# A hybrid decoder step in float32: attention weights turned in pairs of steps, every fourth slot

## The chip, the cores and the metric

The kernel runs on one core of a Trainium2 chip. The metric is the device time of one execution in microseconds (us), taken as the median of several runs. The engines are TensorE (PE, its weight load apart as PEld), VectorE (DVE), ScalarE (ACT), GpSimd (POOL) and SyncE (SP, which here only issues DMAs).

## The reference, cut to what matters

One layer of a Hymba-style decoder: a root-mean-square norm, one input projection for two groups of eight heads of 64 columns, stick-breaking attention for the one group and dilated ALiBi attention for the other, a norm of each head, a gate, and an output projection. It is run for 1024 new prompt tokens and for 8 sequences of 8 tokens with a cache.

```
def stick_breaking(q, k, v, q_pos, bias):
    z = einsum('bqhd,bshd->bhqs', q, k) * (HEAD_DIM ** -0.5) + bias
    mask = s_pos < q_pos
    log_keep = where(mask, log_sigmoid(-z), 0.0)
    log_remain = cumsum(later(log_keep), axis=3, reverse=True)
    a = where(mask, exp(log_sigmoid(z) + log_remain), 0.0)
    return einsum('bhqs,bshd->bqhd', a, v)

def dilated_prompt(q, k, v, slopes, window, dilation):   # for (128,1), (512,4), (2048,16)
    s = einsum('brnqhd,brnkhd->brnhqk', qb, kk) * (HEAD_DIM ** -0.5) - slopes * steps * dilation
    lse = logsumexp(where(valid, s, -inf)); p = exp(s - lse)
    return einsum('brnhqk,brnkhd->brnqhd', p, vv), lse   # combined by their denominators

def gated_branch(o, g, norm_w):
    return (o * rsqrt(mean(o * o) + eps)) * norm_w * silu(g)

y = x + rmsnorm(concat(gated_branch(o_sb, g_sb), gated_branch(o_dl, g_dl)) @ w_out, post_w)
```

## The kernel before

The engines' programs are written out by hand, each as one queue, and meet at semaphores. The prompt's work is cut into eight phases. Phases 1, 3, 5, 7 do the stick-breaking attention of one pair of heads each, phases 2, 4, 6, 8 the dilated attention of one pair. While a phase finishes the attention of its pair, PE also projects the queries, keys, values and gates of a later pair and computes scores for it, so that PE has other matmuls between the dependent ones. A phase 0 projects for the first pair, and a tail behind phase 8 does the sample tokens and the last output tiles.

A phase has 40 slots, two for each of 20 steps. A step (h, g, c) is the attention weights of one head h, two blocks of 128 query rows (g) and a stretch of keys c; 384 or 512 columns. For step k the program does four things. `turn_rows` (T, L845) turns the three or four 128x128 blocks of weights on PE into one of two PSUM banks. ACT's `high_part` (L1185) copies that bank rounded into `split`, and DVE's `low_part` (L1533) writes what the rounding lost; it counts `low_set`. `values` (V, L865 and L866) multiplies both parts by the values into `o_bank`. Each fourth stretch of steps ends in a fold, which adds `o_bank` to `head_t` (copied by ACT at L1136, added by DVE at L1493). Before the change T of step k stands at the start of slot 2k, and V of step k at the end of slot 2k+3, so that V of the last step, V19, falls into slot 1 of the next phase.

In between stand the score pieces (L830; DVE copies them out at L1557 or L1567; ACT and POOL take exponential, logarithm and difference, L1201 to L1208 and L1838; DVE scans them in stick-breaking phases, L1582), the projection units (three matmuls each for high and low parts, L733 to L735; the gates are evacuated at L1451 and L1452 by DVE and taken through L1104, L1106, L1128 by ACT), and small groups: TV0 to TV2 turn new values (L773; ACT evacuates at L1114 to L1119, DVE at L1457 counts `tv_set`), M0 and M1 take the head means (L766). The projection units are spread over the slots by a cost per slot, so that the cost of turns and values shifts units between neighbouring slots.

Turns and small groups use the same two PSUM banks in alternation, in the order that `turn_order` lists. An item may start when the item two places before it has left its bank:

```
            def bank_free(ph, name, before_name, at):
...
                what, j = TURNS[name][at - 2]
                if what == "T":
                    pe.wait_ge(low_set, NSTEPS * (ph - 1) + j + 1)
...
                elif what == "TV":
                    pe.wait_ge(tv_set, 3 * ph + j + 1)
```

Values of a step whose `o_bank` half was last used by another fold wait for that fold (`folded`). All four queues that take part, PE, ACT, DVE and POOL, run strictly in the order written. SP's queue loads weights ahead, stores the new rows, and near the end of phase 7 loads the pages of the cache and the output weights `wo_raw`.

## Time and profile before

| what | value |
|---|---|
| median of 3 runs | 845.02 us (844.65 to 845.57) |
| the profiled execution's own time | 846.25 us |
| its span in the trace | 844.4 us |
| start of phases 1 to 8 on PE | 81.2, 161.6, 241.5, 321.9, 401.8, 482.2, 562.1, 633.5 us |
| start of the tail | 692.8 us |
| busy: PE, DVE, ACT, POOL | 806.1, 571.6, 466.8, 304.5 us |

The span is the time from the first to the last instruction in the trace of one execution. Busy time counts an engine's instructions without its waits. In a row of a timeline the brackets give the idle time just ahead of the instruction and what ended it; "L845" is a line of the program.

### The profile page before, as it was taken

Reading aid. Unit: us, or ns where it says so; the run is one execution under the profiler, and the core shown is the slowest. Engines: PE = TensorE matmul, PEld = TensorE weight load, DVE = VectorE, ACT = ScalarE, POOL = GpSimd, SP = SyncE. Lnnn points to the kernel's source line nnn. Section 1 sums busy time; section 2 is a strip of 40 time slices with the busy share of each in tenths; the row PEclk is TensorE's granted clock in tenths of the full one; section 3 lists DMA queues with packets and bytes.
Section 4 is the critical chain, followed back from the end, with each engine's and each line's share of the span. In section 5 each row is a group of like instructions: output and inputs, shape, how many; then the busy total and the mean of one; then the engine's idle time right before and its main releaser. Section 6 shows DMA issues by size and latency. Waiting matters only on the chain.

```text
span 844.4 us, 15337 instructions
## 1 busy us (share of the span) xinstructions
PE 806.1 (95%) x5567; PEld 706.7 (84%) x5567; DVE 571.6 (68%) x1168; ACT 466.8 (55%) x918; POOL 304.5 (36%) x250
## 2 busy tenths in 40 slices
PE   7999999999999999999999999999989688999997
PEld 5888898999978999998899999988978576777775
DVE  5657897676868877767787676768887674323433
ACT  7526665544676654446676544666666774444432
POOL 1326455221445522224554322344620453223221
PEclk9999999999999999999999999999999799999999
DMA  9231122212312221332131213221213945786621
GB/s 270 48 106 52 45 58 58 71 46 82 119 34 48 80 77 36 78 97 70 42 86 36 70 42 97 83 81 33 71 52 94 324 155 161 220 249 207 205 75 50
DMA packets 140095, 82.50 MB, mean 98 GB/s; under 512 B 44403, under 2 KB 134259, under 8 KB 139764
## 3 DMA queue, kind: packets, MB, share of 16 engines
q1 hardware_dynamic: 138356, 68.94, 28.5%
q10 hardware_dynamic: 1664, 12.58, 4.5%
q8 instruction: 44, 0.72, 0.4%
q14 instruction: 31, 0.25, 0.1%
HBM read 64.46 MB, written 25.43 MB: 106 GB/s over the span
## 4 chain that ended last, share of the span: by engine, by line
PE 71%; ACT 8%; issue 6%; DVE 6%; SPq 4%; DMA 2%; POOL 2%; DVEq 0%; ACTq 0%; POOLq 0%
PE proj_bank L733 13%; PE proj_bank L735 11%; PE proj_bank L734 11%; PE sc_bank L994 9%; PE sc_bank L830 6%; PE sc_bank L845 5%; PE o_bank L866 3%; PE o_bank L865 3%; SPq L603 2%; PE sc_bank L766 2%; DVE work L1582 2%; PE o_bank L928 2%; POOL work L1838 2%; PE proj_bank L872 1%; PE sc_bank L1038 1%
## 5 line engine op out<-in xcount | busy, mean ns | idle before, releaser
L733 PE MATMUL proj_bank<-h_hi,w_hi 128*128 128x384 f32 (+1 forms) x768 | 278.1, 362 | 0.9 <-DVE gated L1452 0.9
L735 PE MATMUL proj_bank<-h_hi,w_lo 128*128 128x384 f32 (+1 forms) x768 | 251.3, 327 | 0.0
L734 PE MATMUL proj_bank<-h_lo,w_hi 128*128 128x384 f32 (+1 forms) x768 | 250.9, 327 | 0.0
L733 PEld LDWEIGHTS proj_bank<-h_hi,w_hi 128*128 128x128 f32 x768 | 144.6, 188 | 25.6 <-issue 21.3
L1533 DVE TENSOR_TENSOR split<-sc_bank,split 128x512 fp32r<-128x512 f32 (+1 forms) x160 | 101.2, 632 | 85.9 <-ACT split L1185 84.9
L1185 ACT ACTIVATE split<-sc_bank 128x512 fp32r<-128x512 f32 (+1 forms) x160 | 87.6, 547 | 115.2 <-PE sc_bank L845 114.4
L1838 POOL TENSOR_TENSOR work<-work 128x896 f32<-128x896 f32 (+7 forms) x64 | 94.8, 1484 | 148.2 <-DVE work L1582 145.9
L734 PEld LDWEIGHTS proj_bank<-h_lo,w_hi 128*128 128x128 f32 x768 | 145.0, 189 | 3.6 <-issue 3.6
L735 PEld LDWEIGHTS proj_bank<-h_hi,w_lo 128*128 128x128 f32 x768 | 144.2, 188 | 0.0
L1812 POOL CAST w_hi<-w_raw 128x512 fp32r<-128x512 f32 x64 | 43.2, 675 | 179.5 <-PE proj_bank L735 89.4
L1582 DVE TENSOR_TENSOR_SCAN work<-work 128x896 f32<-128x896 f32 (+7 forms) x64 | 96.7, 1511 | 16.0 <-ACT work L1203 16.0
L845 PE MATMUL sc_bank<-consts,work 128*128 128x128 f32 x576 | 91.8, 278 | 4.2 <-DVE split L1533 4.2
L1814 POOL TENSOR_TENSOR w_lo<-w_raw,w_hi 128x512 fp32r<-128x512 f32 x64 | 89.8, 1403 | 5.1
L865 PE MATMUL o_bank<-split,v_st 128*128 128x256 f32 x320 | 81.6, 277 | 5.0 <-DVE split L1533 3.8
L866 PE MATMUL o_bank<-split,v_st 128*128 128x256 f32 x320 | 79.9, 283 | 0.0
L845 PEld LDWEIGHTS sc_bank<-consts,work 128*128 128x128 f32 x576 | 64.9, 141 | 5.0 <-issue 4.8
L865 PEld LDWEIGHTS o_bank<-split,v_st 128*128 128x128 f32 x320 | 61.1, 191 | 8.7 <-DVE split L1533 3.3
L1208 ACT ACTIVATE work<-work 128x896 f32<-128x896 f32 (+7 forms) x64 | 42.6, 678 | 36.4 <-POOL work L1838 36.4
L866 PEld LDWEIGHTS o_bank<-split,v_st 128*128 128x128 f32 x320 | 61.2, 191 | 0.3
L1201 ACT ACTIVATE work<-work 128x896 f32<-128x896 f32 (+7 forms) x64 | 43.5, 679 | 21.8 <-POOL work L1838 12.9
L1567 DVE CUSTOM_DVE_ANT_0 work<-sc_bank,tables 128x512 f32<-128x512 f32 (+3 forms) x96 | 49.1, 551 | 5.7 <-PE sc_bank L830 5.0
L830 PE MATMUL sc_bank<-k_hi,q_hi 64*128 64x512 f32 (+1 forms) x192 | 42.5, 432 | 9.3 <-DVE small L1567 5.7
(169 smaller groups left out, 1358.2 us busy)
## 6 DMA issues: line engine op xcount, KB each, us to landing
w_raw<-in_w_in_dram SPq DMA_DIRECT2D x64, 256.0 KB, 2.8
work<-in_x_prompt_dram SPq DMA_DIRECT2D x8, 512.0 KB, 7.9
tables<-in_c_prompt_table_dram ACTq DMA_DIRECT2D x8, 512.0 KB, 4.1
out_dram<-in_cache_k_dil_dram ACTq DMA_DIRECT2D x8, 512.0 KB, 4.0
out_dram<-in_cache_v_dil_dram ACTq DMA_DIRECT2D x8, 512.0 KB, 4.4
kc<-in_cache_k_sb_dram SPq DMA_DIRECT2D x64, 64.0 KB, 1.9
vc<-in_cache_v_sb_dram SPq DMA_DIRECT2D x64, 64.0 KB
wo_raw<-in_w_out_dram SPq DMA_DIRECT2D x8, 512.0 KB, 7.3
```

What stands on the lines that cost most here:

```text
L733: mm(o, w_hi[s][:, k, :], h_hi[:, k, c0:c0 + n_all], start=(k == 0), stop=False)
L734: mm(o, w_hi[s][:, k, :], h_lo[:, k, c0:c0 + n_all], start=False, stop=False)
L735: last = mm(o, w_lo[s][:, k, :], h_hi[:, k, c0:c0 + n_all], start=False, stop=(k == NK - 1))
L830: last = mm(sc_bank[:, h, at:at + cols], q[br][rows, qq], k[br][rows, kk], start=(x == 0), stop=(x == 2))
L845: last = mm(bank[:, P * x:P * x + P], work[:, ROW_OFF[h, n] + P * kb:ROW_OFF[h, n] + P * kb + P], ident, start=True, stop=True, is_transpo ...
L865: mm(o, st, a_hi[:, k % 2, at], start=(c == 0 and x == 0), stop=False, skip_group_check=True)
L866: last = mm(o, st, a_lo[:, k % 2, at], start=False, stop=(c == g and x == 1), skip_group_check=True)
L1185: av(a_hi[:, k % 2, 0:n], turn_bank(name, ("T", k), odd)[:, 0:n], ACT.Copy).then_inc(high_set, 1)
L1533: ve.tensor_tensor(a_lo[:, k % 2, 0:n], turn_bank(name, ("T", k), odd)[:, 0:n], a_hi[:, k % 2, 0:n].bitcast(F32), ALU.subtract).then_inc(l ...
L1582: ve.tensor_tensor_scan(back, back, back, 0.0, ALU.add, ALU.max).then_inc(sb_sum, 1)
L1814: gp.tensor_tensor(w_lo[t % 2][:, ks, :], w_raw[:, h], w_hi[t % 2][:, ks, :].bitcast(F32), ALU.subtract)\
L1838: gp.tensor_tensor(row_tile(r), row_tile(r), sums[:, r % 2, 0:P * (ROWS[r][1] + 1)], ALU.subtract)\
```

## The change

Turns are now written in pairs. T of steps 2m and 2m+1 both stand at the start of slot 4m, V of step 2m at the end of slot 4m+2, and V of step 2m+1 at the end of slot 4m+3. V19 thus stands in slot 39 of its own phase, and neither slot 1 of the next phase nor the place behind the loop of phase 8 holds values. The ACT and DVE programs follow with the high and low parts in pairs. The folds move to slots that follow the new places of the values (slots 23, 28, 39 and 40 on ACT in place of 24, 30 and so on, one later on DVE). The cost per slot, which spreads the projection units, counts the turns and values at their new places.

```diff
--- before.py
+++ after.py
@@ -101,8 +101,9 @@
 STEP_END = {(h, g): STEPS.index((h, g, g)) + 1 for h in range(2) for g in range(4)}
 FOLD_OF = [(0, 1), (1, 1), (0, 0), (1, 0)]
 
-FOLD_LATE = {0: 2, 2: 3}
+FOLD_LATE = {0: 2, 1: 3}
 FOLD_END = [STEP_END[(h, 2 * c)] for h, c in FOLD_OF]
+FOLD_AT = [2 * end + end % 2 for end in FOLD_END]
 
 
 ROW_OFF = {}
@@ -157,6 +158,16 @@
     return 512 if c < g else 384
 
 
+def turned_at(s):
+
+    return (s // 2, s // 2 + 1) if s % 4 == 0 else ()
+
+
+def valued_at(s):
+
+    return (s // 2 - 1,) if s % 4 == 2 else (s // 2,) if s % 4 == 3 else ()
+
+
 def unit_cost(u):
 
     if u is None:
@@ -173,10 +184,10 @@
     for _, p in pieces_at(s):
         cost += 3 * piece_columns(p) + (0 if p == JOINED else 300)
     if not first:
-        if s % 2 == 0:
-            cost += 260 * (step_columns(s // 2) // P)
-        if s % 2 == 1:
-            cost += 2 * step_columns((s // 2 - 1) % NSTEPS)
+        for k in turned_at(s):
+            cost += 260 * (step_columns(k) // P)
+        for k in valued_at(s):
+            cost += 2 * step_columns(k)
     return cost
 
 
@@ -214,8 +225,8 @@
 
     out = []
     for s in range(NS):
-        if name != "first" and s % 2 == 0:
-            out.append(("T", s // 2))
+        if name != "first":
+            out += [("T", k) for k in turned_at(s)]
         out += [u[0] for u in SHARE[name][s] if u and u[0][0] not in TILE]
         if name == "last" and s == LAST_MEAN:
             out.append(("M", 2))
@@ -956,16 +967,14 @@
 
                 ph, br = phase_of(kind, i), 0 if kind == "sb" else 1
                 for s in range(first, NS):
-                    if first == 0 and s % 2 == 0:
-                        turn_rows(ph, s // 2, units, units_before, 1 - br)
+                    for k in turned_at(s) if first == 0 else ():
+                        turn_rows(ph, k, units, units_before, 1 - br)
                     for off, p in pieces_at(s):
                         if lead if off else not first:
                             score(*row_of(kind, i, off), p)
                     project(ph, SHARE[units][s], units, units_before, 1 - br)
-                    if first == 0 and s >= 3 and s % 2 == 1:
-                        values(ph, br, s // 2 - 1)
-                    if s == 1 and ph >= 2:
-                        values(ph - 1, 1 - br, NSTEPS - 1)
+                    for k in valued_at(s) if first == 0 else ():
+                        values(ph, br, k)
                     if units == "last" and s in FIRST_KEYS:
                         turn_keys(0, FIRST_KEYS[s])
                     if units == "last" and s == 33:
@@ -974,9 +983,6 @@
                         small_group(ph, "M", 2, units, units_before, 1 - br)
                     if units == "last" and s in FIRST_OUT:
                         first_output(*FIRST_OUT[s])
-                if units == "last":
-                    values(ph, br, NSTEPS - 1)
-
             attention("dl", -1, "first", None, first=LEAD_FROM)
             attention("sb", 0, "main", "first")
             attention("dl", 0, "main", "main")
@@ -1273,8 +1279,8 @@
                 ph = phase_of(kind, i)
                 now, then = projections(kind, i, units, units_before)
                 for s in range(first, NS):
-                    if first == 0 and s % 2 == 0:
-                        high_part(ph - 1, s // 2, units, int(kind == "sb"))
+                    for k in turned_at(s) if first == 0 else ():
+                        high_part(ph - 1, k, units, int(kind == "sb"))
                     for off, r in rows_at(s, 1):
                         if not (last if off else first):
                             soften(*row_of(kind, i, off), r)
@@ -1287,7 +1293,7 @@
                     if ph >= 2 and s in FOLD_LATE:
                         fold(ph - 1, FOLD_LATE[s])
                     for f in range(2):
-                        if first == 0 and s == 2 * FOLD_END[f] + 2:
+                        if first == 0 and s == FOLD_AT[f]:
                             fold(ph, f)
                     if last and s in HIGH_AT:
                         if HIGH_AT[s] == 0:
@@ -1655,8 +1661,8 @@
                 if first == 0:
                     gate_of[0] = (1, mix(0, i + 3)) if kind == "sb" else (0, mix(0, i))
                 for s in range(first, NS):
-                    if first == 0 and s % 2 == 0:
-                        low_part(ph - 1, s // 2, units, int(kind == "sb"))
+                    for k in turned_at(s) if first == 0 else ():
+                        low_part(ph - 1, k, units, int(kind == "sb"))
                     for off, p in pieces_at(s):
                         if not (last if off else first):
                             copy_scores(*row_of(kind, i, off), p)
@@ -1669,7 +1675,7 @@
                     if ph >= 2 and s - 1 in FOLD_LATE:
                         fold(ph - 1, FOLD_LATE[s - 1])
                     for f in range(2):
-                        if first == 0 and s == 2 * FOLD_END[f] + 3:
+                        if first == 0 and s == FOLD_AT[f] + 1:
                             fold(ph, f)
                     if last and s in (31, 33):
                         late_weight(6 if s == 31 else 7)
```

Line numbers of the changed program are higher by 11 in PE's part and by 6 in those of ACT and DVE. PE's queue near the end of phase 2, before: the values of step 17 and the turns of step 19 behind a projection (T18 stands some 20 rows further ahead, behind V16, and waits for `low_set`).

```order
L733 MATMUL proj_bank<-h_hi,w_hi1 128x320 [waits big_free]
L734 MATMUL proj_bank<-h_lo,w_hi1 128x320
L735 MATMUL proj_bank<-h_hi,w_lo1 128x320
L865 MATMUL o_bank<-split,v_st1 128x256 [waits low_set]
L866 MATMUL o_bank<-split,v_st1 128x256
L865 MATMUL o_bank<-split,v_st1 128x128
L866 MATMUL o_bank<-split,v_st1 128x128
L845 MATMUL sc_bank<-consts,work 128x128 [waits tv_set,probable1]
L845 MATMUL sc_bank<-consts,work 128x128 x2
L733 MATMUL proj_bank<-h_hi,w_hi1 128x320
```

The same place in the changed program:

```order
L876 MATMUL o_bank<-split,v_st1 128x256 [waits low_set]
L877 MATMUL o_bank<-split,v_st1 128x256
L876 MATMUL o_bank<-split,v_st1 128x128
L877 MATMUL o_bank<-split,v_st1 128x128
L856 MATMUL sc_bank<-consts,work 128x128 [waits low_set,probable1]
L856 MATMUL sc_bank<-consts,work 128x128 x2
L856 MATMUL sc_bank<-consts,work 128x128 [waits tv_set,probable1]
L856 MATMUL sc_bank<-consts,work 128x128 x2
L744 MATMUL proj_bank<-h_hi,w_hi1 128x384
```

The turns of step 19 have moved up directly behind those of step 18, and both stand behind the values of step 17; the wait for `tv_set` moved with them, ahead of a slot of projections and the scores.

ACT's queue at the same place, before, from the gate's exponential to the difference's (L1185 is the high part of step 17, L1119 evacuates TV2):

```order
L1104 ACTIVATE turn<-turn 128x384 [waits gate_min,big_done]
L1106 ACTIVATE turn<-turn,one_c 128x384 [waits gate_act]
L1185 ACTIVATE split<-sc_bank 128x384 [waits summed,turned]
L1201 ACTIVATE work<-work 128x1024 [waits sb_diff,copied]
L1203 ACTIVATE work<-work,one_c 128x1024 [waits sb_exp]
L1128 ACTIVATE turn<-turn 128x384 [waits gate_act]
L1114 ACTIVATE stage<-sc_bank 128x256 [waits stage_out1,small_done]
L1116 ACTIVATE stage<-sc_bank 64x128
L1119 ACTIVATE v_st0<-sc_bank 128x2x2x64
L1208 ACTIVATE work<-work 128x1024 [waits sb_diff]
```

In the changed program (L1191 are the high parts of steps 16 and 17, L1125 evacuates TV2):

```order
L1191 ACTIVATE split<-sc_bank 128x384 [waits summed,turned]
L1207 ACTIVATE work<-work 128x1024 [waits sb_diff,copied]
L1209 ACTIVATE work<-work,one_c 128x1024 [waits sb_exp]
L1151 DMA out_9_dram<-in_cache_v_dil_dram 16x8192
L1110 ACTIVATE turn<-turn 128x384 [waits gate_min,big_done]
L1112 ACTIVATE turn<-turn,one_c 128x384 [waits gate_act]
L1207 ACTIVATE work<-work 128x1024 [waits sb_diff,copied]
L1209 ACTIVATE work<-work,one_c 128x1024 [waits sb_exp]
L1134 ACTIVATE turn<-turn 128x384 [waits gate_act]
L1120 ACTIVATE stage<-sc_bank 128x256 [waits stage_out1,small_done]
L1122 ACTIVATE stage<-sc_bank 64x128
L1125 ACTIVATE v_st0<-sc_bank 128x2x2x64
```

The high part of step 17 has moved from between the gate's logarithm and the second pair of exponential and logarithm to the place ahead of the first such pair.

DVE's queue at the start of phase 3, before (L1533 are low parts, L1493 is the fold of the phase before):

```order
L1533 TENSOR_TENSOR split<-sc_bank,split 128x512 [waits high_set]
L1557 TENSOR_SCALAR work<-sc_bank,small 128x128 [waits scored]
L1559 SCALAR_TENSOR_TENSOR work<-sc_bank,small,mask_t 128x128
L1557 TENSOR_SCALAR work<-sc_bank,small 128x128 [waits scored]
L1559 SCALAR_TENSOR_TENSOR work<-sc_bank,small,mask_t 128x128
L1477 TENSOR_TENSOR gated<-gated,turn 128x256 [waits big_free,gate_act]
L1493 TENSOR_TENSOR head_t<-o_bank,head_t 64x512 [waits fold_hi]
L1533 TENSOR_TENSOR split<-sc_bank,split 128x512 [waits high_set]
```

In the changed program:

```order
L1539 TENSOR_TENSOR split<-sc_bank,split 128x512 [waits high_set] x2
L1563 TENSOR_SCALAR work<-sc_bank,small 128x128 [waits scored]
L1565 SCALAR_TENSOR_TENSOR work<-sc_bank,small,mask_t 128x128
L1563 TENSOR_SCALAR work<-sc_bank,small 128x128 [waits scored]
L1565 SCALAR_TENSOR_TENSOR work<-sc_bank,small,mask_t 128x128
L1483 TENSOR_TENSOR gated<-gated,turn 128x256 [waits big_free,gate_act]
L1499 TENSOR_TENSOR head_t<-o_bank,head_t 64x512 [waits fold_hi] x2
```

Two low parts now stand together ahead of the score copies, and two folds follow where one low part stood behind the first fold.

## Rows read from the trace of the kernel before

**Rows 1.** The page's busy times: engine, busy us, share of the span, instructions
```profile
PE 806.1 (95%) x5567; PEld 706.7 (84%) x5567; DVE 571.6 (68%) x1168; ACT 466.8 (55%) x918; POOL 304.5 (36%) x250
```

**Rows 2.** Phase 2: stretch, length, busy per engine, PE's granted clock, DMA share, GB/s
```profile
161.60:241.50 79.90, 78.50 (x528) 71.93 (x527) 57.92 (x128) 42.22 (x83) 25.95 (x21) 1.00 0.27 74
```

**Rows 3.** PE's timeline, end of phase 2: start, duration, instruction, [idle before, releaser]
```profile
228.43 0.51 PE L845 MATMUL sc_bank<-consts,work 128*128 128x128 f32 x3
228.78 0.49 PE L773 MATMUL sc_bank<-consts,turn 128*128 128x128 f32 x3
229.02 0.42 PE L733 MATMUL proj_bank<-h_hi,w_hi 128*128 128x384 f32 x1
229.28 0.34 PE L734 MATMUL proj_bank<-h_lo,w_hi 128*128 128x384 f32 x1
229.46 0.34 PE L735 MATMUL proj_bank<-h_hi,w_lo 128*128 128x384 f32 x1
...
232.09 0.28 PE L866 MATMUL o_bank<-split,v_st 128*128 128x256 f32 x1
233.76 0.52 PE L845 MATMUL sc_bank<-consts,work 128*128 128x128 f32 x3 [1.40 <-DVE split L1533]
```

**Rows 4.** ACT's timeline in the same stretch
```profile
231.48 0.53 ACT L1104 ACTIVATE turn<-turn 128x384 f32<-128x384 f32 x1 [2.95 <-DVE turn L1451]
...
232.56 0.47 ACT L1185 ACTIVATE split<-sc_bank 128x384 fp32r<-128x384 f32 x1
232.93 1.05 ACT L1201 ACTIVATE work<-work 128x1024 f32<-128x1024 f32 x1
...
235.90 0.37 ACT L1119 ACTIVATE v_st<-sc_bank 128x256 fp32r<-128x256 f32 x1
```

**Rows 5.** DVE's timeline, end of phase 2 and start of phase 3
```profile
228.56 2.37 DVE L1582 TENSOR_TENSOR_SCAN work<-work 128x1024 f32<-128x1024 f32 x1 [1.44 <-ACT work L1203]
...
236.37 0.42 DVE L1457 TENSOR_TENSOR v_st<-sc_bank,v_st 128x256 fp32r<-128x256 f32 x1 [2.75 <-ACT v_st L1119]
...
248.92 0.67 DVE L1493 TENSOR_TENSOR head_t<-o_bank,head_t 64x512 f32<-64x512 f32 x1
```

**Rows 6.** PE's timeline, start of phase 3
```profile
247.69 1.13 PE L766 MATMUL sc_bank<-mean_t,consts 128*128 128x512 f32 x2 [0.28 <-DVE split L1533]
...
249.70 0.35 PE L865 MATMUL o_bank<-split,v_st 128*128 128x256 f32 x1 [0.35 <-issue]
...
260.93 0.34 PE L830 MATMUL sc_bank<-k_hi,q_hi 64*128 64x128 f32 x2 [0.84 <-DVE work L1557]
```

**Rows 7.** PE's timeline, two sets of turns late in phase 3
```profile
306.45 0.60 PE L845 MATMUL sc_bank<-consts,work 128*128 128x128 f32 x4
...
314.20 0.49 PE L845 MATMUL sc_bank<-consts,work 128*128 128x128 f32 x3
```

**Rows 8.** DVE's timeline in the same stretch
```profile
308.58 0.69 DVE L1533 TENSOR_TENSOR split<-sc_bank,split 128x512 fp32r<-128x512 f32 x1
...
314.78 0.42 DVE L1457 TENSOR_TENSOR v_st<-sc_bank,v_st 128x256 fp32r<-128x256 f32 x1 [1.75 <-ACT v_st L1119]
```

**Rows 9.** PE's timeline, late in phase 7 and at the end of phase 8
```profile
625.43 0.55 PE L773 MATMUL sc_bank<-consts,turn 128*128 128x128 f32 x3 [0.84 <-DVE split L1533]
...
692.32 0.39 PE L865 MATMUL o_bank<-split,v_st 128*128 128x256 f32 x1 [0.45 <-DVE split L1533]
```

**Rows 10.** SP's DMA queue: start, duration, transfer
```profile
627.06 0.65 SPq L538 DMA_DIRECT2D out_dram<-stage  x1
```

**Rows 11.** ACT's timeline in phase 8
```profile
664.87 1.06 ACT L1269 ACTIVATE wo_hi<-wo_raw 128x1024 fp32r<-128x1024 f32 x1 [4.64 <-DMA wo_raw<-in_w_out_dram]
```

**Rows 12.** Three stretches of phase 8 and the tail, columns as in rows 2
```profile
664.00:674.00 10.00, 5.44 (x27) 5.22 (x28) 6.57 (x24) 9.13 (x20) 7.93 (x6) 0.50 1.04 405
712.90:715.00 2.10, 0.16 (x1) 0.00 (x0) 1.65 (x4) 1.88 (x6) 2.01 (x2) 1.00 0.47 135
715.00:718.50 3.50, 3.38 (x11) 2.83 (x12) 2.05 (x5) 0.60 (x1) 1.74 (x1) 0.51 0.61 166
```

## The prediction

> **What bounds the kernel now.** I read the share of busy time per engine first, then a table by phase, then PE's timeline around every gap, and last the timelines of the engine that each gap names. PE is busy 806 of 844 us [rows 1], and in a phase such as 161.6 to 241.5 us it lacks 1.4 of 79.9 [rows 2]. So PE's own work sets the time, and a change of order can only move PE's few waits. They lie in three places: where a dilated phase ends and a stick-breaking one begins (2 to 3, 4 to 5, 6 to 7), where phase 7 hands over to phase 8, and in phase 8 and the tail.
>
> **The change on PE's own work: nothing.** It turns and multiplies the same blocks. Would two turns in a row be cheaper than two apart? Three turns, followed by the three of a small group, take 0.35 us (228.43 to 228.78); those three, followed by a projection, take 0.24 us, and the projection's first matmul takes 0.26 us instead of 0.18 [rows 3], so 0.32 in all. A turn costs 0.11 to 0.12 us whatever follows. The bound for 80 pairs is 0.03 us each way, 2.4 us in all; I take zero, since 0.35 holds a change of tile that a pair lacks.
>
> **In the middle of a phase: nothing.** A turn at 306.45 has its low part done at 309.27 (308.58 + 0.69) [rows 7, 8], 2.8 us later. In the changed kernel the values of the first turn of a pair come two slots later, some 4 us, and those of the second three. The second turn's evacuation stands behind the first's (0.5 us on ACT, 0.7 on DVE), which still fits. The price if this cover were gone is a rival below.
>
> **End of a dilated phase (three times).** The turns use two banks by turns, and each waits for the item two places before it in the order T15 TV1 T16 T17 TV2 T18 T19. That order is unchanged, but T19 now stands directly behind T18, in slot 36 instead of 38. In the row of before, T18 waits 1.40 us idle for T17's low part, from 232.2 to 233.76 with the drain, 1.56 us [rows 3]. This wait goes: T17 is turned two slots sooner, right behind T16. But T19 waits for TV2's evacuation, which ends on DVE at 236.79 [rows 5]. In the new order ACT still has everything ahead of it that it had: the gate's exponential waits for DVE's copy behind the scan at 228.56, then the exponential and logarithm of 1024 columns, then the evacuation at 235.90 [rows 4, 5]. T17's high part (232.56, 0.47 us) goes ahead of the first exponential, which delays the scan by as much as it frees behind it. So the set time stays near 236.8. PE wants T19 at about 233.3: 232.2, plus values V17 0.4 and T18 0.35, plus 0.4 that T15 waits earlier for TV0's bank. The wait is 3.5 us in place of 1.56, **+1.95**. Bounds: 2.7, if T17's high part frees its 0.47 us and the chain behind the scan catches up 0.3 more, to 4.2, if T15 does not wait and the scan comes 0.3 later. Behind T19 on PE's queue stand the scores and projections of slots 36 to 39 and the next phase's first pair, so all of these move with it, and the engines that evacuate them.
>
> **Start of the stick-breaking phase behind it (three times).** V0 stands one slot earlier (slot 2 instead of 3) and waits for the fold of the phase before. On DVE that fold ended at 249.59 (248.92 + 0.67), and PE's V0 waited for it until 249.70, with 0.35 us of idle shown and 0.5 with the drain [rows 5, 6]. In the new order a second low part (0.67 us) stands ahead of the fold, and everything comes later by what T19 lost: I put its end at 250.6 and the time at which PE wants V0 at 249.5, the wait at 1.1, **+0.6**. What goes is the wait of the small group M0 for a low part, 0.28 us of idle shown at 247.69 and 0.4 with the drain, **-0.4**, and the one of the score at 260.93 for copies on DVE, 0.84 [rows 6], because PE arrives there 1.5 us later than the copies end, **-0.85**. Sum of the two places: 1.95 + 0.6 - 0.4 - 0.85 = +1.3.
>
> **The clock.** After PE was idle for most of 712.9 to 715.0 (busy 0.16 of 2.1 us) the granted clock was 0.51 for the next 3.5 us [rows 12], that is the 1.2 GHz level instead of 2.4, a loss of 3.5 x 0.49 = 1.7 us. After the 1.4 us of idle at T18 there is no such fall: the phase around it has 1.00 [rows 2]. A wait of 3.5 us is longer than the one that did it, so I expect a fall at each of the three places. Of its 1.7 us, 1.1 is hidden, because V0 would have waited that long for DVE anyway. So +0.6, and **+1.9 for each of the three boundaries, +5.7** (without a fall +1.3 each, +3.9).
>
> **End of a stick-breaking phase (1, 3, 5).** The same order, with a shorter chain: TV2's bank is set at 315.20 (314.78 + 0.42) [rows 8], while T18 came at 314.20 [rows 7], and T19 will want to come 0.8 us later, at 315.0. T17's high part ahead of ACT's queue makes the set time some 0.4 us later. So a wait of about 0.65, **+0.65 each, +1.95** (0 to 0.9).
>
> **Phase 7 into 8, and the tail.** TV2 of phase 7 waits 0.84 us for T15's low part [rows 9], 1.0 with the drain. In the new order T15 is turned earlier, and this wait goes. The staged value rows that leave on SP's queue at 627.06 [rows 10] then leave 0.85 us earlier, and behind them on that queue stand the pages of the cache and w_out's rows, for which ACT waits 4.64 us at 664.87 [rows 11], which stalls PE in phase 8. So that gap shrinks with the earlier issue instead of eating the gain. At the end V19 waits 0.45 us [rows 9], 0.6 with the drain, for its low part; its turn now stands two slots earlier, and this goes too. Inside phase 8 pairs and key turns meet at other places than before; I see a few tenths each way there and take nothing. So -0.85 - 0.6, about **-1.5**, with bounds of 0 (ACT waits just as long for w_out) and -2.5 (another microsecond, since the last pages of the cache are loaded behind V19 and the tail waits for them).
>
> **Sum.** 5.7 + 1.95 - 1.5 = +6.15 us on the profiled execution's 846.25, so 852.4. That execution is 1.2 us above the median of the runs, 845.02, so on the median **851.2**. Without a clock fall it is 849.4; with every term at its dear end (1.3 + 1.7 = 3.0 for each dilated boundary where V0 hides nothing, 0.9, 0) it is 856.7. The likeliest case's own range is 848.5 to 854.
>
> One rule speaks against the change and can be weighed here. The rows of a phase's middle say that evacuation is hidden and a pair costs nothing [rows 7, 8]; were that so at the phase's end too, only the -1.5 would be left, 843.5. The Trainium skill, Perfetto Trace Analysis, section Optimizing Tensor Performance, Matmuls, has independent groups rotate through different PSUM banks, so that the evacuation of one overlaps the matmuls of the next; a pair behind a small group takes both turn banks at once and leaves nothing to overlap. By it the waits of the forecast appear, and with them 851.2. The rows at 233.76 and 236.37 [rows 3, 5] are on its side for this place.
>
> **Rivals.**
> Worse: the clock does not come back within 3.5 us. In phase 8 it stayed at 0.50 for the ten us from 664 [rows 12], with PE fed in pieces. If V0's wait keeps it low in the same way, a fall costs up to 5 us instead of 1.7, 3.3 more at each of up to three boundaries: 854.5 to 861. For it: two waits within 13 us. Against it: between them PE has its full supply of projections. The same rival holds a middle of phases in which the second turn's low part is late by 0.1 us for each pair (80 pairs, +8).
> Wash: TV2's evacuation comes about 1.3 us sooner than I put it, since the order of ACT and DVE meets other gaps. T19's wait is then about 2.2 us, no clock falls, the later waits give it back, and 1.95 - 1.5 remain: 845.5. For it: ACT is idle before the gate's exponential for 2.95 us [rows 4]. Against: it waits there for DVE's copy behind the scan, which the change does not bring forward.
> Faster: TV2's bank is set before 234.9, so that T19 waits no longer than T18 did. This is the point that decides. It needs ACT to reach the evacuation 1.9 us sooner, for example because the second exponential and logarithm of 1024 columns (from 232.93 on) no longer stand ahead of it in time. Then M0's and the score's waits go, 1.25 each time, nothing is added after stick-breaking phases, and the tail gives 1.5: 845.02 - 3.75 - 1.5 = 839.8. Against it: the written order keeps both ahead of the evacuation. For it: T18's, M0's, the score's and V19's waits are real, and all of them stand behind late turns.
>
> **How the numbers follow.** Forecast 0.58 (848.5 to 854), worse 0.10 (854.5 to 861), wash 0.14 (844 to 847), faster 0.18 (839 to 843). Runs of this kernel tell a change of about 0.2% (1.7 us) from none. So slower is the forecast and the worse case, 0.68; same is the wash, 0.14; faster 0.18. The range from 843.5 to 856.0 leaves out nearly all of the faster case and the upper part of the worse one, together 0.2 at most.
>
> **What would show it.** Right: at the end of phases 2, 4 and 6 a gap of 3 to 4 us ahead of the second set of turns, released by DVE's write of v_st, no gap ahead of the first; the granted clock at about 0.5 in the 3 us behind it; a V0 gap near 1 us released by the fold's line; gaps of about 0.6 us in phases 1, 3 and 5; none ahead of TV2 in phase 7 and of the last values. Wrong: gaps at T19 under 1.6 us, or new gaps released by the low parts in the middle of phases.

## The result and the profile after

The change made the kernel slower. Over four runs of each, the changed kernel took 858.72 us (857.42 to 860.75) and the kernel before 845.30 us (844.65 to 846.77): ratio 1.016, with an interval of 1.0143 to 1.0177. The forecast was 851.2 with a range from 843.5 to 856.0, so the direction was right and the size was not: +13.4 us in place of +6.2. The profiled execution of the changed kernel took 857.79 us with a span of 856.0, 0.9 us less than its median; that of the kernel before took 846.25, 0.95 us more than its median. So the two traces show 11.5 of the 13.4 us.

PE's work is the same; its busy time rose by 7 us [rows 1]. Page of the changed kernel, as in rows 1:

```profile
PE 813.4 (95%) x5567; PEld 711.5 (83%) x5567; DVE 568.6 (66%) x1168; ACT 465.7 (54%) x918; POOL 299.5 (35%) x250
```

The phases start on PE at other times. The lengths in this table are differences of the starts.

| stretch | before: start, length | after: start, length | change of length |
|---|---|---|---|
| up to phase 1 | 0, 81.2 | 0, 82.6 | +1.4 |
| phase 1 (stick-breaking) | 81.2, 80.4 | 82.6, 83.5 | +3.1 |
| phase 2 (dilated) | 161.6, 79.9 | 166.1, 83.8 | +3.9 |
| phase 3 | 241.5, 80.4 | 249.8, 79.9 | -0.5 |
| phase 4 | 321.9, 79.9 | 329.7, 83.8 | +3.9 |
| phase 5 | 401.8, 80.4 | 413.5, 80.2 | -0.2 |
| phase 6 | 482.2, 79.9 | 493.7, 83.8 | +3.9 |
| phase 7 | 562.1, 71.4 | 577.5, 69.4 | -2.0 |
| phase 8 | 633.5, 59.3 | 646.9, 58.8 | -0.5 |
| tail | 692.8, 151.6 | 705.6, 150.4 | -1.2 |

The end of phase 2 looks as forecast. PE's timeline of the changed kernel there (TV2's turns, those of step 18, those of step 19), to be held against [rows 3]:

```profile
233.11 0.49 PE L784 MATMUL sc_bank<-consts,turn 128*128 128x128 f32 x3
...
236.93 0.52 PE L856 MATMUL sc_bank<-consts,work 128*128 128x128 f32 x3
240.93 0.52 PE L856 MATMUL sc_bank<-consts,work 128*128 128x128 f32 x3 [3.48 <-DVE v_st L1463]
```

The wait of T18 (1.40 us) is gone, and T19 waits 3.48 us for the write of v_st. ACT's timeline of the changed kernel shows why, as [rows 4] do for before: the gate's exponential waits for DVE, and TV2's evacuation (L1125) stands behind it and behind the exponential and logarithm of 1024 columns.

```profile
235.84 0.53 ACT L1110 ACTIVATE turn<-turn 128x384 f32<-128x384 f32 x1 [2.87 <-DVE turn L1457]
236.40 0.62 ACT L1112 ACTIVATE turn<-turn,one_c 128x384 f32<-128x384 f32 x1
236.93 1.04 ACT L1207 ACTIVATE work<-work 128x1024 f32<-128x1024 f32 x1
238.00 1.15 ACT L1209 ACTIVATE work<-work,one_c 128x1024 f32<-128x1024 f32 x1
...
239.89 0.37 ACT L1125 ACTIVATE v_st<-sc_bank 128x256 fp32r<-128x256 f32 x1
```

DVE in the changed kernel (compare [rows 5]) has nothing to do for 4.14 us ahead of its part of that evacuation, so it is ACT that is late; and the fold that V0 waits for, the third of phase 2, ends at 254.9. (In phases 1 to 7 of the changed kernel the last two folds stand on ACT in slots 0 and 1 of the next phase and on DVE one slot later, not in the slots 39 and 40 that the description of the change names.)

```profile
233.01 2.29 DVE L1588 TENSOR_TENSOR_SCAN work<-work 128x1024 f32<-128x1024 f32 x1 [1.36 <-ACT work L1209]
...
240.36 0.42 DVE L1463 TENSOR_TENSOR v_st<-sc_bank,v_st 128x256 fp32r<-128x256 f32 x1 [4.14 <-ACT v_st L1125]
...
254.19 1.40 DVE L1499 TENSOR_TENSOR head_t<-o_bank,head_t 64x512 f32<-64x512 f32 x2
```

V0 itself, in PE's timeline, starts 0.3 us behind it and without a wait:

```profile
255.17 0.28 PE L876 MATMUL o_bank<-split,v_st 128*128 128x256 f32 x1
```

Behind T19's wait the granted clock fell. Three stretches of the changed kernel, columns as in [rows 2]:

```profile
236.00:241.00 5.00, 1.52 (x12) 1.31 (x12) 0.86 (x3) 4.93 (x9) 1.78 (x1) 1.00 0.04 11
241.00:244.20 3.20, 3.20 (x15) 2.18 (x15) 3.20 (x4) 0.98 (x3) 1.14 (x1) 0.65 0.17 50
244.20:248.00 3.80, 3.80 (x24) 3.63 (x23) 2.50 (x5) 1.46 (x3) 2.46 (x2) 0.85 0.00 0
```

That is 3.2 x 0.35 + 3.8 x 0.15 = 1.7 us of PE's work lost, the figure taken from [rows 12]. Where the start of phase 3 had three waits [rows 6], the changed kernel has none: PE comes later, and ACT and DVE are done. The idle times of the three sum to 1.47 us. The prediction counts a wait from the moment at which PE would have started the item at its usual spacing and calls the difference the drain: T18 of [rows 3] from 232.2, where the idle time begins at 232.36, about 0.15 us more. So counted, phase 3 gives back some 1.9 us of the 3.9, which is an estimate.

At the end of phase 3 (compare [rows 7, 8]) T19 waits too, by PE's timeline of the changed kernel; and in slot 22 a score waits, which it did not before:

```profile
293.42 0.50 PE L841 MATMUL sc_bank<-k_hi,q_hi 64*128 64x512 f32 x2 [0.29 <-DVE samp L1448]
...
322.29 0.52 PE L856 MATMUL sc_bank<-consts,work 128*128 128x128 f32 x3 [0.59 <-DVE v_st L1463]
```

At the start of phase 1, where before only M0 waited for a low part (0.94 us at 88.86), V0 now waits for its low part, a turn behind it for the head mean, and later M1 for the low part of step 4, which now is turned one slot ahead of it:

```profile
90.37 0.35 PE L876 MATMUL o_bank<-split,v_st 128*128 128x256 f32 x1 [1.53 <-DVE split L1539]
...
93.81 0.55 PE L856 MATMUL sc_bank<-consts,work 128*128 128x128 f32 x3 [0.45 <-ACT mean_t L1094]
...
104.82 1.12 PE L777 MATMUL sc_bank<-mean_t,consts 128*128 128x512 f32 x2 [0.49 <-DVE split L1539]
```

In phase 7, TV2 waits less than in [rows 9] and no longer for a low part; in phase 8, ACT waits 1.01 us for w_out's rows and not 4.64 [rows 11]:

```profile
638.14 0.52 PE L784 MATMUL sc_bank<-consts,turn 128*128 128x128 f32 x3 [0.43 <-DVE turn L1450]
```

```profile
675.65 1.06 ACT L1275 ACTIVATE wo_hi<-wo_raw 128x1024 fp32r<-128x1024 f32 x1 [1.01 <-DMA wo_raw<-in_w_out_dram]
```

The eight loads of these rows take 6.06 us of SP's queue in the trace of before and 3.93 in that of the changed kernel (SP's timelines, before and then after). They start 24.8 and 24.4 us behind the start of phase 8, so 2.1 of the 3.6 us by which ACT's wait is shorter come from the loads themselves, which the change does not touch. In two kernels further down that keep the turns of before, they take 4.07 and 3.94 us, and ACT waits 0.49 and 0.81 us.

```profile
658.30 6.06 SPq L596 DMA_DIRECT2D wo_raw<-in_w_out_dram  x8
```

```profile
671.26 3.93 SPq L607 DMA_DIRECT2D wo_raw<-in_w_out_dram  x8
```

### The profile page after: what moved, and what is told of

Its sections match the earlier page's. It is cut to its first block and busy times, and to the rows that moved or that the text cites. A ratio compares the mean times of both kernels' runs of the same rounds, so it can differ in the third digit from the quotient of the medians.

```text
span 856.0 us, 15337 instructions
## 1 busy us (share of the span) xinstructions
PE 813.4 (95%) x5567; PEld 711.5 (83%) x5567; DVE 568.6 (66%) x1168; ACT 465.7 (54%) x918; POOL 299.5 (35%) x250
## 5 line engine op out<-in xcount | busy, mean ns | idle before, releaser
L744 PE MATMUL proj_bank<-h_hi,w_hi 128*128 128x384 f32 (+1 forms) x768 | 275.1, 358 | 0.5 <-DVE gated L1458 0.5
L1539 DVE TENSOR_TENSOR split<-sc_bank,split 128x512 fp32r<-128x512 f32 (+1 forms) x160 | 94.7, 630 | 56.7 <-ACT split L1191 56.5
L1191 ACT ACTIVATE split<-sc_bank 128x512 fp32r<-128x512 f32 (+1 forms) x160 | 80.7, 550 | 68.5 <-PE sc_bank L856 67.5
L1588 DVE TENSOR_TENSOR_SCAN work<-work 128x896 f32<-128x896 f32 (+7 forms) x64 | 102.5, 1601 | 17.2 <-ACT work L1209 17.0
L856 PE MATMUL sc_bank<-consts,work 128*128 128x128 f32 x576 | 81.0, 279 | 13.4 <-DVE v_st L1463 12.9
L1820 POOL TENSOR_TENSOR w_lo<-w_raw,w_hi 128x512 fp32r<-128x512 f32 x64 | 84.9, 1327 | 5.1
L856 PEld LDWEIGHTS sc_bank<-consts,work 128*128 128x128 f32 x576 | 64.1, 142 | 16.1 <-issue 13.4
L1201 ACT ACTIVATE work<-work,small 128x896 f32<-128x896 f32 (+7 forms) x64 | 49.5, 774 | 12.7 <-DVE small L1573 6.3
```

The lines of the kernel that those rows point to most:

```text
L744: mm(o, w_hi[s][:, k, :], h_hi[:, k, c0:c0 + n_all], start=(k == 0), stop=False)
L856: last = mm(bank[:, P * x:P * x + P], work[:, ROW_OFF[h, n] + P * kb:ROW_OFF[h, n] + P * kb + P], ident, start=True, stop=True, is_transpo ...
L1191: av(a_hi[:, k % 2, 0:n], turn_bank(name, ("T", k), odd)[:, 0:n], ACT.Copy).then_inc(high_set, 1)
L1539: ve.tensor_tensor(a_lo[:, k % 2, 0:n], turn_bank(name, ("T", k), odd)[:, 0:n], a_hi[:, k % 2, 0:n].bitcast(F32), ALU.subtract).then_inc(l ...
L1588: ve.tensor_tensor_scan(back, back, back, 0.0, ALU.add, ALU.max).then_inc(sb_sum, 1)
L1820: gp.tensor_tensor(w_lo[t % 2][:, ks, :], w_raw[:, h], w_hi[t % 2][:, ks, :].bitcast(F32), ALU.subtract)\
```

## Experiments: undoing one place at a time

The first theory was that of the prediction: the pair T18, T19 behind TV2's bank is what costs, by its wait and by the clock behind it. The rival was that pairs cost elsewhere. Four kernels, each the changed kernel with one edit, ran on one chip beside the kernel before (845.78 us).

**The last turn apart.** Edit, with ACT and DVE following:

```diff
+def turned_now(s, kind):
+    if kind in SPLIT_LAST and s in (NS - 4, NS - 2):
+        return (NSTEPS - 2,) if s == NS - 4 else (NSTEPS - 1,)
+    return turned_at(s)
-                    for k in turned_at(s) if first == 0 else ():
+                    for k in turned_now(s, kind) if first == 0 else ():
```

> One edit to the changed kernel: the turns of step 19 stand in slot 38 again instead of directly behind those of step 18, in all phases; its values stay in slot 39, all other pairs stay. Theory (the pair behind TV2's bank is what costs, by its wait and by the clock that falls behind it): the 3.5 us waits at the ends of phases 2, 4 and 6 go, the granted clock stays at 1.00 behind them, and no wait of T18 comes back; some 1.9 us of waits at the start of the next phase (M0, V0, score) return, since PE comes there 5 us earlier. -3.4 for each of three dilated boundaries and -0.8 for each of three others: about 846, 843 to 850. Rival (the pairs in the middle of the phases and the earlier first values cost as much): it stays above 853.

Measured: 859.17 us, ratio 1.0152 (1.0117 to 1.0188), no better than the changed kernel. The theory fell in this form. T19's wait is gone, but V18 and V19 wait in its place, both for low parts. PE at the end of phase 2:

```profile
240.28 0.52 PE L864 MATMUL sc_bank<-consts,work 128*128 128x128 f32 x3 [0.32 <-DVE v_st L1471]
243.31 0.39 PE L884 MATMUL o_bank<-split,v_st 128*128 128x256 f32 x1 [1.19 <-DVE split L1547]
...
248.27 0.58 PE L884 MATMUL o_bank<-split,v_st 128*128 128x256 f32 x1 [2.47 <-DVE split L1547]
```

ACT of the same kernel, ahead of step 19's high part (L1199): T19 had ended by 240.9, but the gate's exponential and logarithm and the difference's exponential stand ahead of its high part on the queue, and ACT waits 4.20 us for the gate unit's copy on DVE:

```profile
245.13 0.53 ACT L1118 ACTIVATE turn<-turn 128x384 f32<-128x384 f32 x1 [4.20 <-DVE turn L1465]
245.69 0.61 ACT L1120 ACTIVATE turn<-turn,one_c 128x384 f32<-128x384 f32 x1
246.21 1.04 ACT L1222 ACTIVATE work<-work 128x1024 f32<-128x1024 f32 x1
247.15 0.47 ACT L1199 ACTIVATE split<-sc_bank 128x384 fp32r<-128x384 f32 x1
```

**The same in dilated phases alone** (`SPLIT_LAST = ("dl",)`).

> The same edit in the dilated phases alone; in stick-breaking phases the last two steps stay a pair. Theory: 846 plus 3 x 0.8 = 848.5, and the waits of 0.8 us at the ends of phases 1, 3 and 5 stay. Rival (stick-breaking ends cost twice what their wait shows, by what they delay): 850 or more. If the dilated ends were not the cause: above 855.

Measured: 859.76 us, ratio 1.0160 (1.0125 to 1.0194); the theory fell here too. The waits of T19 stay in phases 1, 3 and 5, and V18 and V19 wait at the dilated ends as in the run above.

**TV2 evacuated first.** PE's order is untouched; on ACT:

```diff
+                    ended = ended_at(now, then, s, 0)
+                    early = units == "main" and ("TV", 2) in ended[3][1]
+                    if early:
+                        evacuate(*ended)
                     for off, r in rows_at(s, 1):
...
                     follow(*ended_at(now, then, s, 1))
-                    evacuate(*ended_at(now, then, s, 0))
+                    if not early:
+                        evacuate(*ended)
```

> PE's order is that of the changed kernel; on ACT alone the evacuation of TV2 (three copies) is moved ahead of the exponential and logarithm of the 1024 columns that stood before it. Theory (T19 waits for these two because ACT runs its queue in order): the write of v_st on DVE ends 2.6 us sooner, T19's wait falls from 3.5 to about 1 us in dilated phases and to nothing in stick-breaking ones, and with so short a wait the clock does not fall. About 848, 844 to 851. Rival (TV2 is late by its own PE or DVE work, not by ACT's queue): the wait stays above 3 us and the time above 856.

Measured: 853.90 us, ratio 1.0114 (1.0078 to 1.0150). T19's wait fell to 0.89 us as expected, and it vanished in stick-breaking phases. But V0 of phase 3 now waits 2.68 us for the fold, and the clock falls there instead. (In phases 5 and 7 V0 waits 2.66 and 2.68 us; the clock falls in phase 7 and not in phase 5.) PE, and then two stretches:

```profile
236.34 0.52 PE L856 MATMUL sc_bank<-consts,work 128*128 128x128 f32 x3 [0.89 <-DVE v_st L1468]
...
251.99 0.35 PE L876 MATMUL o_bank<-split,v_st 128*128 128x256 f32 x1 [2.68 <-DVE head_t L1504]
```

```profile
249.20:251.90 2.70, 0.10 (x1) 0.00 (x0) 2.68 (x8) 2.60 (x5) 0.00 (x0) 1.00 0.32 92
251.90:256.00 4.10, 4.01 (x14) 3.01 (x15) 2.46 (x2) 2.15 (x4) 1.52 (x1) 0.59 0.00 0
```

Phases 2 and 3 together last 163.0 us here, 163.7 in the changed kernel and 160.3 before: most of what T19 gave back, V0 took.

**V0 a slot later.**

```diff
 def valued_at(s):
+    if s in (2, 3):
+        return () if s == 2 else (0, 1)
```

> The values of step 0 move from the end of slot 2 to slot 3, directly ahead of those of step 1, in every phase. Theory (V0 waits for a low part that is late only in phase 1, where DVE is behind): the 1.5 us wait of phase 1 falls to about 1, elsewhere nothing: 858 (857 to 859), the same as the changed kernel within what can be told. Rival (V0 ahead of its fold costs 0.6 to 1 us at each of seven phase starts): 853 to 855.

Measured: 857.50 us, ratio 1.0143 (1.0111 to 1.0176), as the theory had it for the time. But the wait of phase 1 did not shrink to 1 us; it passed to M0, 1.45 us, for the same low part.

So each of these edits moved a wait to the next item, for the last of them in phase 1. The new theory: around a dilated end and the phase start behind it, ACT and DVE run one long chain (scan, gate's copy on DVE, gate's exponentials on ACT, high and low parts behind these, fold), which ends later than PE. The order of before put V19 in the next phase's slot 1 and V0 in slot 3, behind that chain. The change brought T19, V19 and V0 ahead of its end, three waits one behind the other, of which the first hides the others. Old theory: pairs behind TV2. Four more kernels, again beside the kernel before (845.51 us), tell them apart.

**Before, with V19 alone moved.** No pair at all:

```diff
-                    if s == 1 and ph >= 2:
-                        values(ph - 1, 1 - br, NSTEPS - 1)
+                    if first == 0 and s == NS - 1:
+                        values(ph, br, NSTEPS - 1)
...
-                if units == "last":
-                    values(ph, br, NSTEPS - 1)
```

> The kernel before, with no pair at all: only the values of step 19 stand at the end of slot 39 of their own phase instead of in slot 1 of the next (in phase 8 inside the loop). New theory: V19 meets the chain: a wait of 2.5 us and a clock fall at the ends of phases 2, 4 and 6, of which the waits of M0 and the score give back some: 851, 848 to 855. Old theory (pairs alone cost): 845, the same as before.

Measured: 851.68 us, ratio 1.0078 (1.0056 to 1.0099). This is nearly half of the loss without any pair. In its trace phases 2 to 7 together are 10.7 us longer than before, more than the 8.9 of the changed kernel. Phase 8 and the tail are 6.5 us shorter; ACT's shorter wait for w_out is a part of that, and the rest was not explained. PE at the end of phase 2, and the stretch behind it with the clock at 0.50:

```profile
244.00 0.58 PE L865 MATMUL o_bank<-split,v_st 128*128 128x256 f32 x1 [2.50 <-DVE split L1530]
```

```profile
243.90:247.00 3.10, 3.00 (x12) 3.00 (x13) 1.99 (x6) 1.68 (x4) 2.71 (x3) 0.50 0.31 86
```

**Evacuation first and V0 later, together**, both edits shown above.

> Both edits of e3_evacuate_first and e4_first_values_later on the changed kernel: all pairs stay, V19 stays in its own phase, but TV2 is evacuated ahead of the exponential and V0 stands in slot 3 with V1. New theory: T19 waits 1 us and V0 about 1, both too short for the clock to fall: 846, 844 to 849. Rival (the chain is only handed on again, to M0, V1 or the score): 851 to 854.

Measured: 850.85 us, ratio 1.0067 (1.0051 to 1.0084), between the two theories' numbers. The two edits gave 4.8 and 1.2 us apart (858.7 less 853.9 and 857.5), and 7.9 together, but the first of these is known to some 3 us only. The traces tell more: phases 2 to 7 last 480.8 us in the changed kernel, 478.5 and 479.4 with one edit, 473.3 with both and 471.9 before, and the clock falls in these phases three times in the changed kernel, twice and three times with one edit, and never with both or before. At 1.7 us for a fall, 5.1 of the 7.6 us that both edits save there are the clock: each edit alone leaves a long wait, and with both T19 waits 0.89 us and V0 0.95, and the clock stays at 1.00. PE, and the stretch behind V0:

```profile
237.65 0.52 PE L858 MATMUL sc_bank<-consts,work 128*128 128x128 f32 x3 [0.89 <-DVE v_st L1470]
...
253.29 0.35 PE L878 MATMUL o_bank<-split,v_st 128*128 128x256 f32 x1 [0.95 <-issue]
```

```profile
253.00:257.00 4.00, 3.71 (x26) 3.74 (x27) 3.90 (x5) 3.96 (x7) 0.00 (x0) 1.00 0.00 0
```

**Ends as before, and middle pairs only.** In both, the last two steps of phases 1 to 7 stand as before (T18 in slot 36, T19 in 38, V18 in 39, V19 carried); the second also takes the first pair apart.

```diff
+def turned_now(s, last):
+    if not last and s in (NS - 4, NS - 2):
+        return (NSTEPS - 2,) if s == NS - 4 else (NSTEPS - 1,)
+    if s in (0, 2):                       # second kernel only
+        return (s // 2,)
+    return turned_at(s)
+def valued_now(s, last):
+    if not last and s in (NS - 2, NS - 1):
+        return () if s == NS - 2 else (NSTEPS - 2,)
+    if s in (2, 3):                       # second kernel only
+        return () if s == 2 else (0, 1)
+    return valued_at(s)
+                    if s == 1 and ph >= 2:
+                        values(ph - 1, 1 - br, NSTEPS - 1)
-FOLD_LATE = {0: 2, 1: 3}
+FOLD_LATE = {0: 2, 2: 3}
```

> From the changed kernel, the last two steps of phases 1 to 7 as before: turns of 18 in slot 36, of 19 in slot 38, values of 18 in slot 39, those of 19 carried into slot 1 of the next phase, the last fold in slot 2. All other pairs stay, so V0 stands in slot 2. New theory (a chain of ACT and DVE, the gates' exponentials and the scan with the low parts and folds behind it, ends later than PE at each dilated boundary; values that stand a slot or two earlier than before meet it as a wait over 2 us, and the clock falls behind it): no wait at the end of phase 2, but V0 waits some 2.5 us for the fold at the start of phase 3; about 852, 849 to 855. Old theory (the pair T18, T19 behind TV2 is the cost): 846 to 848.

> As e5_ends_as_before, and the first two steps apart too: turns of step 0 in slot 0, of step 1 in slot 2, the values of both in slot 3. Pairs remain for steps 2 to 17. New theory: no value stands ahead of the chain, so no wait over 1.2 us at any boundary, no clock fall, and T18's wait of before (1.4 us, three times) is gone as well: 842.5, 840 to 846. Rival (pairs in the middle of a phase cost by themselves): 850 or more.

Measured: 873.70 us, ratio 1.0336 (1.0316 to 1.0356), and 855.06 us, ratio 1.0113 (1.0096 to 1.0129). In the first, both theories' forecasts missed by more than 20 us; in the second, the rival's number held and the new theory fell. In the first, T1 stands directly behind T0 and so waits for the low part of step 19, which the gate delays as in the first experiment; PE at the start of phase 3:

```profile
248.40 1.12 PE L870 MATMUL sc_bank<-consts,work 128*128 128x128 f32 x4 [3.52 <-DVE split L1555]
...
258.31 0.36 PE L890 MATMUL o_bank<-split,v_st 128*128 128x256 f32 x1 [1.86 <-issue]
```

The second has no wait that long. Its dilated phases take 79.2 us, 0.7 less than before. Phases 1, 3, 5 and 7 take 1.2, 2.7, 3.1 and 3.7 us more, with a wait of M1 for the low part of step 4 and shorter ones at the phase start; in phase 7 the clock falls once, behind M1's wait of 1.59 us. PE in phase 3:

```profile
243.33 0.44 PE L762 MATMUL proj_bank<-h_hi,w_hi 128*128 128x384 f32 x1 [0.79 <-DVE gated L1478]
249.35 1.12 PE L795 MATMUL sc_bank<-mean_t,consts 128*128 128x512 f32 x2 [0.43 <-DVE split L1559]
...
265.06 1.12 PE L795 MATMUL sc_bank<-mean_t,consts 128*128 128x512 f32 x2 [1.28 <-DVE split L1559]
```

So pairs are not free in the first ten slots of a stick-breaking phase: in the bank order M1 stands behind T5 instead of T4, and so waits for step 4 instead of step 3. In phase 3 the idle times sum to 3.27 us against 1.48 before, which is 1.8 of the 2.7 us, and M1's 1.28 is the largest of them; where the rest goes was not tried.

**Is the chain ACT's order?** Three last kernels, beside the kernel before (845.78 us). The first two edit the kernel before. On ACT at the end of phases 1 to 6, the high part of step 17 goes ahead of the gate's exponential, and TV2's evacuation ahead of the 1024-column pair:

```diff
+                    late = units == "main" and s in (33, 34)
+                    if late and s == 34:
+                        evacuate(*ended_at(now, then, s, 1))
+                        evacuate(*ended_at(now, then, s, 0))
                     for off, r in rows_at(s, 1):
...
-                    evacuate(*ended_at(now, then, s, 0))
+                    if not late:
+                        evacuate(*ended_at(now, then, s, 0))
```

> The kernel before, PE's order untouched; on ACT alone, at the end of each phase 1 to 6, the high part of step 17 goes ahead of the gate's exponential and logarithm, and TV2's evacuation ahead of the second exponential and logarithm of 1024 columns. Theory (PE's waits at a dilated end are ACT's queue order): T18's wait of 1.4 us goes three times, and part of it returns at the phase start behind it, where the chain of gates and fold is next: 842.5, 840.5 to 844.5. Rival (all of it returns there): 845, the same.

Measured: 841.35 us, ratio 0.9948 (0.9932 to 0.9964): faster than both kernels, by 4.4 us against the one before. The high part of step 17 on ACT now starts at 229.25, when its turns are done, in the gap in which ACT used to wait for the gate, and T18 shows no idle time on PE. ACT, and then PE:

```profile
229.25 0.49 ACT L1185 ACTIVATE split<-sc_bank 128x384 fp32r<-128x384 f32 x1 [0.43 <-PE sc_bank L845]
231.77 0.53 ACT L1104 ACTIVATE turn<-turn 128x384 f32<-128x384 f32 x1 [2.02 <-DVE turn L1456]
...
233.27 0.37 ACT L1119 ACTIVATE v_st<-sc_bank 128x256 fp32r<-128x256 f32 x1
```

```profile
232.75 0.52 PE L845 MATMUL sc_bank<-consts,work 128*128 128x128 f32 x3
```

The dilated phases take 78.6 us instead of 79.9, which is 4.0 us for the three, and phases 1, 3 and 5 take 80.5 instead of 80.4: there almost nothing was given back. Phase 7 is 1.6 us longer, with a fall of the clock late in it that the trace of before does not have, and phase 8 and the tail are 3.5 us shorter; the edit touches neither. The high part and the evacuation moved forward together here, and no value was moved ahead of them. T18's wait was for step 17, so the high part alone can have removed it; the two moves were not tried apart.

**And the fold earlier**, on the kernel just shown: the third fold on ACT in slot 39 and on DVE ahead of the next phase's first low part.

```diff
+                    if first == 0 and s == NS - 1 and not last:
+                        fold(ph, 2)
...
+                    if ph >= 2 and s == 0:
+                        fold(ph - 1, 2)
                     if first == 0 and s % 2 == 0:
                         low_part(ph - 1, s // 2, units, int(kind == "sb"))
```

> As e9_before_act_order on the kernel before, and the third fold of a phase stands earlier, on ACT in slot 39 ahead of the gate and on DVE ahead of the first low part of the next phase. Theory: V0's wait of 0.5 us goes too: 841, 839 to 844. Rival (handed on to the score at slot 9 or to M0): the same as e9.

Measured: 843.00 us, ratio 0.9966 (0.9950 to 0.9981). The rival holds: V0 waits no more, but M0 and the score of slot 9 wait longer, and there is no gain over the kernel without it.

**The same folds on the changed kernel with both repairs** (both late folds ahead of the first low parts).

> As e7_evacuate_first_v0_later, and the last two folds of a phase stand earlier: on ACT at the end of slot 39 behind the gate, on DVE ahead of the first low parts of the next phase. Theory (V0's remaining wait of 1.5 us is the fold standing behind two low parts and four copies): it goes at three boundaries, 847, 845 to 849. Rival (the low part of step 0 is just as late, so V0 waits for that): 850 to 851.

Measured: 853.53 us, ratio 1.0083 (1.0063 to 1.0103), slower than either number. The rival is nearer in kind: DVE does the folds first, the low part of step 0 starts 1.6 us later behind the start of the phase, and something waits for it, though M0 and not V0:

```profile
251.19 1.12 PE L779 MATMUL sc_bank<-mean_t,consts 128*128 128x512 f32 x2 [1.64 <-DVE split L1547]
```

## Why the prediction was wrong

**What held.** PE's work was unchanged, and it was waits that moved. T19's wait was put at 3.5 us and measured 3.48; its cause, ACT's order ahead of TV2's evacuation, was shown by the run that moved that evacuation alone. T18's wait went, a fall of the clock cost 1.7 us, and the waits of M0 and of the score at slot 9 went. The term for a dilated boundary, +1.9, measured +2.0 (3.9 less 1.9 given back in the next phase). In its sum the clock's loss was to cover V0's wait, and V0 does not wait: it starts at 255.17, just behind the fold's end at 254.9, and 1.7 us sooner it would have had to wait. How long, where 1.1 us was put, this trace does not show. The gap near 1 us at V0 that the prediction lists as a sign of being right did not come, and by its own sum it could not. The rule of the Trainium skill that the prediction weighed (Perfetto Trace Analysis, section Optimizing Tensor Performance, Matmuls: independent groups rotate through different PSUM banks) has the trace on its side at T19 with 3.48 us, but the run in which T19 stands apart again was no faster (859.17), so the rule names a wait and not what sets the time.

**What failed is the sum**, by terms that were too small or missing: the starts and ends of stick-breaking phases and the middle of a phase. Against the trace's +11.5 us the sum had +6.15:

- **Stick-breaking ends, "+0.65 each".** T19's wait was sized right (0.59 us idle, 0.78 with the drain), but the step took it for the whole. A score of slot 22 waits another 0.3 us, and in phase 5 T15 0.25, which they did not before. Phase 3 is 0.5 shorter after giving back 1.9, so about 1.4 was added there, and 1.7 in phase 5: some 1.8 us more than the sum had in these two.
- **The start of phase 1 has no term at all.** Phase 1 is 3.1 us longer and the sum had 0.65 for it. The rows at 90.37, 93.81 and 104.82 are three waits that pairs make there, 2.5 us of idle time in place of M0's 0.94. The prediction counted V0, M0 and the fold only for the starts behind dilated phases. V19, which is now counted in its own phase, makes 0.4 of the 3.1.
- **"In the middle of a phase: nothing"** failed in the first ten slots: M1 now waits for step 4 (0.49 us in phase 1), since the pair moved up in the bank order. The kernel with middle pairs only, 855.06, shows that this is not small when the other waits are gone.
- **Phase 7, 8 and tail, "-1.5".** Phase 7 is 2.0 shorter, of which 1.9 is what its start gives back; phase 8 and the tail are 1.7 shorter. So the number, -1.5, came out, by luck. TV2's wait fell by 0.4 us and not by 0.85. ACT's wait for w_out fell by 3.6 us, mostly because the loads were quicker in this execution; and in phase 8 values wait 1.87 and 2.13 us for low parts (at 672.77 and 677.97) in place of 1.06 and 0.66, where the prediction saw a few tenths each way. Phase 8 and the tail last between 204.5 and 212.7 us in the thirteen traces, so one pair of traces cannot size this term.
- The head of the program, which the change does not touch, is 1.4 us longer in this execution; the section on the hardware says why. It belongs to the run and not to the change.

The rival that was nearest is the worse one, 854.5 to 861, but not by its mechanism: the clock came back within some 4 us. The faster rival asked for TV2's evacuation before the pair of 1024 columns; that is not what the written order does, but the kernel in which ACT was rearranged so, on the order of before, is the one that beat both.

The prediction's larger gap is that it treated each boundary as a list of waits, each with its own price. The runs show one chain and several items of PE that meet it: repair one, and the next waits. In the traces, two edits that save 2.3 and 1.4 us apart in phases 2 to 7 save 7.6 together. The chain did not foretell everything: both kernels with the ends as before came out far from its numbers.

**What stays open.** The changed kernel with both repairs is still 5.3 us slower than before, and 3.5 in the trace. Of these, the start of phase 1 is 2.4 (82.8 us there against 80.4), phases 2 to 7 are 1.3, the head is 1.3, and phase 8 and the tail give 1.6 back. Why the medians differ by 1.9 us more than the two traces is open; the slow loads of w_out in the trace of before may be a part of it. The runs of the changed kernel spread over 3.3 us against 2.1, and their mean granted clocks (0.983 to 0.988) do not put them in the order of their times.

## What to carry to other kernels

Before moving an operation forward in a hand-written order, look at what its inputs stand behind on the evacuating engines' queues, and at all items near it that wait for the same chain; the price is set by where that chain ends, not by the wait seen first. A value that is carried into the next stage may be the cover of a late chain, and taking the carry away alone cost 6 us here. The gain lay in the order of the engine that PE waits for: putting short copies ahead of the exponentials on ACT was worth 4.4 us without touching PE.

## What the runs showed of the hardware

The length of an idle time alone did not tell whether the granted clock fell behind it, from the level of 2.4 GHz to that of 1.2. In phases 1 to 6, idle times of 0.9 to 1.5 us on PE were followed by no fall ([rows 3], and the row at 253.29 of the kernel with both repairs). A wait of 1.61 us late in phase 7 was followed by one in three kernels and by none in the kernel before. Waits near 2.5 us went either way within one execution: with the last turn apart, V19 waits 2.47, 2.48 and 2.48 us at the ends of phases 2, 4 and 6, and the clock fell by the end of the first two and not of the third. With V19 alone moved it fell at all three waits of 2.50 to 2.52 us. Of nine waits of 3.42 to 3.52 us in three kernels, eight were followed by a fall; behind that of 3.51 us at the start of phase 7, in the first kernel with its ends as before, the clock was 1.00 over the next 7 us. Behind the first and the third wait of V19 with the last turn apart:

```profile
248.00:252.00 4.00, 3.73 (x17) 3.73 (x18) 2.60 (x7) 2.41 (x6) 1.95 (x2) 0.57 0.37 108
576.30:580.30 4.00, 3.97 (x29) 3.58 (x30) 2.89 (x7) 2.83 (x7) 1.71 (x2) 1.00 0.46 128
```

An idle time of 1.98 us in the head of the program, the same in the kernel before and the changed one, went either way: in the kernel before the clock was 1.00 over the 20 us around it, in the changed kernel 0.91, and phase 1 starts at 81.2 and 82.6 us. The same pair of cases is seen in the other kernels: phase 1 starts between 80.9 and 81.8 us in nine of the thirteen profiled runs, and between 82.5 and 82.9 in four; five of the nine have the pairs. The first line is of before, the second of the changed kernel:

```profile
15.00:35.00 20.00, 16.82 (x111) 14.61 (x111) 17.81 (x24) 15.83 (x37) 4.22 (x5) 1.00 0.47 94
```

```profile
15.00:35.00 20.00, 16.91 (x104) 14.69 (x102) 17.43 (x23) 15.36 (x36) 3.99 (x5) 0.91 0.45 94
```

ACT ran its queue strictly in the written order: 4.20 us of idle time with a high part ready behind the gate's exponential (the row at 245.13). The Trainium skill, PSUM — Partial Sum Buffer, section Engine vs sequencer instructions, states that ScalarE's queue is a strict FIFO; the trace agrees, and the run with the short copies ahead shows what it is worth here, 4.4 us.
